# Half tiles of the output projection in pairs in a hybrid decoder step

## The chip, the cores and the metric

The kernel runs on one core of one Trainium2 chip. The metric is the device time of one execution in microseconds (us); three timed runs of the kernel before gave 2975.53, 2978.03 and 2979.44 us, median 2978.03. The engines are TensorE (PE, matmuls; its weight loads are listed apart as PEld), VectorE (DVE), ScalarE (ACT), GpSimd (POOL) and SyncE (SP), whose queue issues most DMAs. TensorE's clock has two levels here, 1.2 and 2.4 GHz; the profile gives the granted clock as a share of 2.4 GHz, so 0.50 and 1.00.

## The reference

One layer of a decoder trunk on 320 tokens: 256 of a prompt and 8 sequences of 8 new tokens each.

```
x += 0.5 * swiglu(rms_norm(x))                     # first feed-forward
xn = rms_norm(x); p = xn @ w_in                    # one input projection
a  = rms_norm(nsa(p)) * attn_gain                  # 1024 wide, sparse attention
h  = rms_norm(hgrn2(p)) * hg_gain * silu(gate)     # 8 heads x 128, gated linear recurrence
x += concat([a, h]) @ w_out                        # output projection, 2048 x 2048
x += 0.5 * swiglu(rms_norm(x))                     # second feed-forward

hgrn2 of the prompt, chunk by chunk of 64 tokens (4 chunks):
  o = (q*exp(b)) @ S + (masked q.k with decay) @ v
  S = exp(b_last) * S + (k*exp(b_last-b))^T @ v
hgrn2 of the samples: the same with one chunk of 8 tokens and a state for each of the 8 sequences
```

## The kernel before

Tokens lie along the free dimension: an activation tile is 128 channels by 320 tokens. A weight is split into a high and a low part in fp32r, an activation too, and each product is three matmuls (high x high, high x low, low x high).

The output projection is 32 half tiles: half tile i has 8 x 3 = 24 matmuls of 128x128 by 320 (`pe_out`, L1733). Half tiles 0 to 15 use the attention half of the input, ready early; 16 to 31 need the eight recurrence heads. So the first sixteen are spread over the recurrence as filler, and the other sixteen run behind it in one stretch. Half tile i needs its weight loaded (`out_load`, SP), its high part (`act_out`, ACT, tile `ohi`), its low part (`dve_out`, DVE, tile `olo`; two buffers each), and a PSUM bank, one of two, from which `dve_out_evict` adds it to `xt`.

The recurrence is written out in 20 beats; each engine walks the beats in its own program order, and semaphores tie the engines. There is no scheduler: the code order is the order on each engine.

- Even beats 0 to 8, chunk c = beat/2 (4 is the samples): PE does the scores (`pe_hgrn_scores`, L1757) and turns the keys (L1764). DVE masks the scores (`dve_masked`, tile `am`), ACT copies the turned keys (`act_keys`, L1811, tile `kst`).
- Odd beats 1 to 7: PE does the results (`pe_hgrn_results`): outputs (L1777, L1779) and then the state (L1784). It waits for both `am` and `kst` ahead of the first of them (L1770, L1771).
- Beats 10 to 17: one sample head each (`pe_head`): outputs (L1900, L1902), then the state of 8 sequences (L1911).
- Beats 12 to 19: the head's sum of squares (`pe_head_sum`, L1949), then the root on ACT, reciprocal and two scalings on DVE, the high part on ACT, the low part on POOL. The last of these, of head 7, is needed by the last three matmuls of half tile 16.

The table `OUT_AT` puts half tile b behind the work of beat b for beats 0 to 10, and half tiles 11 to 15 behind beats 12, 14, 17, 18 and 19. ACT and DVE make the parts of the next half tile in the same beat (L2001, L2045), and SP loads five ahead (L1115).

Of the kernel before, what the change touches and what calls it, by code (L numbers as in the profile page):

```python
# [49 lines left out]
N_OUT = 2 * KT  # L50
# [36 lines left out]
def build(nc, io, scr):  # L87
    ctx = ExitStack()
    with ctx:
# [989 lines left out]
            sp.dma_start(io["o_hgrn_sample"][0, :, h].rearrange("b d e -> d b e"), s0[h % SLOTS][:, :, :]  # L1079
                         ).then_inc(s[f"sn_out{h % SLOTS}"], 16)  # L1080

        OUT_AT = {**{b: b for b in range(11)}, 12: 11, 14: 12, 17: 13, 18: 14, 19: 15}
        BEAT_OF = {i: b for b, i in OUT_AT.items()}
        BEATS = 20

        def out_buffer(i):
# [2 lines left out]
        def out_load(sp, i):  # L1089
            if i < 4:  # L1090
                sp.wait_ge(s["lo_ready"], IN0 + N_IN + 3 + i // 2)
            else:
                sp.wait_ge(s["o_lo"], i - 3)
            sp.dma_start(oraw[:, out_buffer(i), :], io["w_mix_out"][i]).then_inc(s[f"o_raw{i % 4}"], 16)

        def mix_sync(sp):

            for i in range(2):
                out_load(sp, i)
            sp.wait_ge(s["s_o"], 4 * NB + 1)  # L1100
            sp.dma_start(xt[:, :, :], scr["x"]).then_inc(s["xt_ld"], 16)
            for i in range(2, 4):
                out_load(sp, i)
            sp.wait_ge(s["tile_done"], IN0 + N_IN + 2)
            for h in range(SLOTS):
                state_in(sp, h)
            for b in range(BEATS):
                if b == 9:
                    sp.wait_ge(s["h_st"], 4)
                    sp.dma_start(io["o_hgrn_prompt"][0, 0].rearrange("h d e -> d h e"), st[:, :, :]).then_inc(s["y_out"], 16)  # L1110
                if b >= 11 and b - 11 < HG:
                    state_out(sp, b - 11)
                if b >= 12 and SLOTS <= b - 12 + SLOTS < HG:
                    state_in(sp, b - 12 + SLOTS)
                if b in OUT_AT and OUT_AT[b] + 5 < N_OUT:  # L1115
                    i = OUT_AT[b]
                    if i == 0:
                        out_load(sp, 4)
                    out_load(sp, i + 5)
            for i in range(21, N_OUT):  # L1120
                out_load(sp, i)
            for k in range(SLOTS):
                sp.wait_ge(s[f"sn_out{k}"], 16 * (HG // SLOTS))
# [580 lines left out]
        def act_mixed_hi(act, x):  # L1704
            act.wait_ge(s["o_ap"], x + 1)
            act.activation(xh[:, x, :], mixed(x), ACT.Copy).then_inc(s["x_hi"], 1)
# [6 lines left out]
        def act_out(act, i):  # L1713
            act.wait_ge(s[f"o_raw{i % 4}"], 16 * (i // 4 + 1))
            if i >= 2:
                act.wait_ge(s["o_done"], i - 1)
            else:
                act.wait_ge(s["tile_done"], IN0 + N_IN + 2)
            act.activation(ohi[:, i % 2, :], oraw[:, out_buffer(i), :], ACT.Copy).then_inc(s["o_hi"], 1)

        def dve_out(dve, i):
            dve.wait_ge(s["o_hi"], i + 1)
            dve.tensor_tensor(olo[:, i % 2, :], oraw[:, out_buffer(i), :], ohi[:, i % 2, :].bitcast(F32), ALU.subtract
                              ).then_inc(s["o_lo"], 1)

        def dve_out_evict(dve, i):
            m = i % KT
            dve.wait_ge(s["o_done"], i + 1)
            if i == 0:
                dve.wait_ge(s["xt_ld"], 16)  # L1730
            dve.tensor_tensor(xt[:, m, :], xt[:, m, :], bank[i % 2][:, 0:T], ALU.add).then_inc(s["o_ev"], 1)

        def pe_out(pe, i):  # L1733
            pe.wait_ge(s["o_lo"], i + 1)
            if i >= 2:
                pe.wait_ge(s["o_ev"], i - 1)
            for k in range(8):
                x = 8 * (i // KT) + k
                if i % KT == 0:
                    pe.wait_ge(s["x_lo"], x + 1)  # L1740
                c = slice(k * P, (k + 1) * P)
                pe.matmul(bank[i % 2][:, 0:T], ohi[:, i % 2, c], xh[:, x, :], start=k == 0, stop=False)  # L1742
                pe.matmul(bank[i % 2][:, 0:T], ohi[:, i % 2, c], xl[:, x, :], start=False, stop=False)  # L1743
                mm = pe.matmul(bank[i % 2][:, 0:T], olo[:, i % 2, c], xh[:, x, :], start=False, stop=k == 7)  # L1744
            mm.then_inc(s["o_done"], 1)
# [222 lines left out]
        def mix_pe(pe):  # L1968
            pe_in(pe)
            pe.wait_ge(s["ev"], EV_IN)  # L1970
            pe.wait_ge(s["s_o"], 4 * NB + 1)
            pe_att_sums(pe)
            pe.wait_ge(s["hv_eva"], 3)
            pe.wait_ge(s["hv_evd"], 3)
            for b in range(BEATS):
                if b < 2 * (NC + 1):
                    if b % 2 == 0:
                        pe_hgrn_scores(pe, b // 2)
                    elif b // 2 < NC:
                        pe_hgrn_results(pe, b // 2)  # L1980
                elif b - 10 < HG:
                    pe_head(pe, b - 10)
                if b >= 12:
                    pe_head_sum(pe, b - 12)
                if b in OUT_AT:
                    pe_out(pe, OUT_AT[b])
            for i in range(KT, N_OUT):
                pe_out(pe, i)

        def mix_act(act):  # L1990
            act_in(act)
            act_out(act, 0)
            act.wait_ge(s["s_o"], 4 * NB + 1)
            act_att_squares(act)
            act.wait_ge(s["h_cum"], HG)
            act_decays(act, 0)
            act_carried(act, 0)
            for x in range(8):
                act_mixed_hi(act, x)
            for b in range(BEATS + 1):  # L2000
                if b in OUT_AT:  # L2001
                    act_out(act, OUT_AT[b] + 1)
                if b < 2 * (NC + 1):
                    if b % 2 == 0:
                        if b // 2 < NC:
                            act_decays(act, b // 2 + 1)
                        act_keys(act, b // 2)
                    elif b // 2 < NC:
                        act_carried(act, b // 2 + 1)
                    else:  # L2010
                        act.activation(flat(proj[:, T_HG:T_HG + HG, :]), flat(proj[:, T_HG:T_HG + HG, :]), ACT.Silu)
                if 0 <= b - 11 < HG:
                    act_head_square(act, b - 11)
                if 0 <= b - 12 < HG:
                    act_head_root(act, b - 12)
                if 0 <= b - 13 < HG:
                    act_mixed_hi(act, 8 + b - 13)
            for i in range(KT, N_OUT):
                if i + 1 < N_OUT:
                    act_out(act, i + 1)  # L2020
                if i > KT:
                    act_next_x(act, i - KT - 1)
# [7 lines left out]
        def mix_dve(dve):  # L2030
            link = Chain(dve, s["dve_chain"])
            dve_in(dve, link)
            link(dve.memset(am[:, :, :], 0.0))
            dve_out(dve, 0)
            dve.wait_ge(s["h_cum"], HG)
            dve_decays(dve, 0)
            dve_att_scale(dve)
            dve_decayed(dve, link, 0)
            for b in range(BEATS):
                if b < 2 * NC:  # L2040
                    if b % 2 == 0:
                        dve_decays(dve, b // 2 + 1)
                    else:
                        dve_decayed(dve, link, b // 2 + 1)
                if b in OUT_AT:  # L2045
                    i = OUT_AT[b]
                    if i:
                        dve_out_evict(dve, i - 1)
                    dve_out(dve, i + 1)
                if b < 2 * (NC + 1):  # L2050
                    if b % 2 == 0:
                        dve_masked(dve, b // 2)
                    elif b // 2 < NC:
                        dve_results(dve, link, b // 2)
                if 0 <= b - 10 < HG:
                    dve_head(dve, link, b - 10)
                if 0 <= b - 12 < HG:
                    dve_head_scale(dve, link, b - 12)
            for i in range(KT, N_OUT):
                dve_out_evict(dve, i - 1)  # L2060
                if i + 1 < N_OUT:
                    dve_out(dve, i + 1)
                if i >= KT + 2:
                    dve_split_x(dve, 2, i - KT - 2)
            dve_out_evict(dve, N_OUT - 1)
            for m in (KT - 2, KT - 1):
                dve_split_x(dve, 2, m)
# [248 lines left out]
```

## Time and profile before

| | us |
|---|---|
| median of three runs | 2978.03 |
| the profiled execution | 2977.91 |
| its span | 2976.1 |
| TensorE busy in the span | 2914.7 (98%) |
| VectorE busy | 1478.0 (50%) |
| ScalarE busy | 969.4 (33%) |

The times in the rows count from the start of the span. The 20 beats run from 1785.33 to 1975.43 us, 190.10 us in all; half tile 17 starts at 1975.43. In that stretch the mean granted clock is 0.76, in the 53.06 us behind it 1.00. A stretch of the windows view gives for each engine its busy time and the number of its instructions, and then the granted clock, the DMA share and GB/s. In the chain of waits each row is a start, a duration and what the chain went through then.

### The profile page before, as it was taken

Reading aid. Unit: us, or ns where it says so; the run is one execution under the profiler, and the core shown is the slowest. Engines: PE = TensorE matmul, PEld = TensorE weight load, DVE = VectorE, ACT = ScalarE, POOL = GpSimd, SP = SyncE. Lnnn points to the kernel's source line nnn. Section 1 sums busy time; section 2 is a strip of 40 time slices with the busy share of each in tenths; the row PEclk is TensorE's granted clock in tenths of the full one; section 3 lists DMA queues with packets and bytes.
Section 4 is the critical chain, followed back from the end, with each engine's and each line's share of the span. In section 5 each row is a group of like instructions: output and inputs, shape, how many; then the busy total and the mean of one; then the engine's idle time right before and its main releaser. Section 6 shows DMA issues by size and latency. Waiting matters only on the chain.

```text
span 2976.1 us, 46764 instructions
## 1 busy us (share of the span) xinstructions
PE 2914.7 (98%) x18952; PEld 2760.0 (93%) x18952; DVE 1478.0 (50%) x1828; ACT 969.4 (33%) x1097; POOL 130.5 (4%) x193
## 2 busy tenths in 40 slices
PE   8999999999999999999999989999999999999999
PEld 5788999999999999998888878789999999999999
DVE  4424444434444444456566667575444434444433
ACT  3423232222232334334332253234333223222222
POOL 2110000000000000110000000120000000000000
PEclk9999999999999999999999997789999999999999
DMA  8364555455455454542336651335545455455454
GB/s 214 100 196 121 147 155 155 127 151 173 142 155 145 127 166 142 199 159 101 104 119 212 213 170 55 112 114 163 154 142 151 125 146 172 146 150 154 116 149 139
DMA packets 637320, 437.45 MB, mean 147 GB/s; under 512 B 20109, under 2 KB 621901, under 8 KB 629661
## 3 DMA queue, kind: packets, MB, share of 16 engines
q1 hardware_dynamic: 634210, 419.13, 47.0%
q0 software_dynamic: 2608, 13.71, 1.5%
q10 hardware_dynamic: 380, 2.93, 0.3%
q8 instruction: 83, 1.36, 0.2%
q14 instruction: 39, 0.32, 0.0%
HBM read 422.33 MB, written 21.65 MB: 149 GB/s over the span
## 4 chain that ended last, share of the span: by engine, by line
PE 95%; DVE 3%; ACT 1%; issue 1%; DMA 0%; POOL 0%; ACTq 0%; DVEq 0%
PE bank L410 21%; PE bank L411 21%; PE bank L412 21%; PE bank L746 4%; PE bank L748 4%; PE bank L747 4%; PE bank L671 2%; PE bank L673 2%; PE bank L672 2%; PE bank L1366 2%; PE bank L1742 1%; PE bank L1743 1%; PE bank L1744 1%; PE bank L1195 1%; PE bank L1911 1%; PE bank L2197 1%
## 5 line engine op out<-in xcount | busy, mean ns | idle before, releaser
L410 PE MATMUL bank<-xh,whi 128*128 128x320 f32 x2816 | 871.7, 310 | 1.4 <-DVE wlo L324 1.4
L411 PE MATMUL bank<-xl,whi 128*128 128x320 f32 x2816 | 871.1, 309 | 0.0
L412 PE MATMUL bank<-xh,wlo 128*128 128x320 f32 x2816 | 871.1, 309 | 0.0
L324 DVE TENSOR_TENSOR wlo<-wraw,whi 128x2048 fp32r<-128x2048 f32 (+1 forms) x305 | 612.5, 2008 | 487.4 <-ACT whi L320 485.7
L320 ACT ACTIVATE whi<-wraw 128x2048 fp32r<-128x2048 f32 (+1 forms) x305 | 513.1, 1682 | 718.5 <-PE bank L412 718.5
L410 PEld LDWEIGHTS bank<-xh,whi 128*128 128x128 f32 x2816 | 529.7, 188 | 2.0 <-issue 1.9
L411 PEld LDWEIGHTS bank<-xl,whi 128*128 128x128 f32 x2816 | 529.7, 188 | 0.0
L412 PEld LDWEIGHTS bank<-xh,wlo 128*128 128x128 f32 x2816 | 529.5, 188 | 0.0
L410 PE MATMUL bank<-hh,whi 128*128 128x320 f32 x1408 | 436.8, 310 | 9.1 <-DVE hl L378 9.1
L411 PE MATMUL bank<-hl,whi 128*128 128x320 f32 x1408 | 436.4, 310 | 0.0
L412 PE MATMUL bank<-hh,wlo 128*128 128x320 f32 x1408 | 436.3, 310 | 0.0
L410 PEld LDWEIGHTS bank<-hh,whi 128*128 128x128 f32 x1408 | 265.5, 189 | 10.2 <-DVE hl L378 10.2
L746 PE MATMUL bank<-xh,whi 128*128 128x320 f32 (+1 forms) x848 | 272.4, 321 | 2.4 <-DVE wlo L731 1.3
L412 PEld LDWEIGHTS bank<-hh,wlo 128*128 128x128 f32 x1408 | 265.5, 189 | 0.0
L411 PEld LDWEIGHTS bank<-hl,whi 128*128 128x128 f32 x1408 | 265.5, 189 | 0.0
L748 PE MATMUL bank<-xh,wlo 128*128 128x320 f32 (+1 forms) x848 | 263.7, 311 | 0.0
L747 PE MATMUL bank<-xl,whi 128*128 128x320 f32 (+1 forms) x848 | 263.6, 311 | 0.0
L340 ACT ACTIVATE sg<-tg 128x320 f32<-128x320 f32 x88 | 41.6, 472 | 450.0 <-DVE tg L362 449.9
L746 PEld LDWEIGHTS bank<-xh,whi 128*128 128x128 f32 (+1 forms) x848 | 160.0, 189 | 27.1 <-issue 24.1
L726 ACT ACTIVATE whi<-wraw 128x2048 fp32r<-128x2048 f32 x52 | 99.4, 1912 | 251.5 <-PE bank L748 245.0
L362 DVE TENSOR_TENSOR tg<-bank,rs 128x320 f32<-128x320 f32 x88 | 43.3, 492 | 242.6 <-PE bank L412 242.6
L747 PEld LDWEIGHTS bank<-xl,whi 128*128 128x128 f32 (+1 forms) x848 | 160.1, 189 | 0.7
(338 smaller groups left out, 3036.0 us busy)
## 6 DMA issues: line engine op xcount, KB each, us to landing
wraw<-in_w_ffn_gate_up SPq DMA_DIRECT2D x176, 1024.0 KB, 5.4
wraw<-in_w_ffn_down SPq DMA_DIRECT2D x128, 704.0 KB, 4.5
wraw<-in_w_mix SPq DMA_DIRECT2D x52, 1024.0 KB, 5.0
pages<-in_cache_cmp SPq DMA_DIRECT2D x128, 128.0 KB, 2.1
oraw<-in_w_mix_out SPq DMA_DIRECT2D x32, 512.0 KB, 3.3
k_sel<-in_slc_k SPq DMA_DIRECT2D x64, 128.0 KB, 2.0
s_v<-in_slc_v SPq DMA_DIRECT2D x64, 128.0 KB
o_win_sample<-in_state_win_kv POOLq DMA_DIRECT2D x8, 1008.0 KB, 15.6
```

The costliest lines, as they stand in the source:

```text
L320: act.activation(whi[:, a % 2, 0:size], wraw[:, a % RAW, 0:size], ACT.Copy).then_inc(s["hi_ready"], 1)
L324: dve.tensor_tensor(wlo[:, a % 2, 0:size], wraw[:, a % RAW, 0:size], whi[:, a % 2, 0:size].bitcast(F32), ALU.subtract).then_inc(s["lo_read ...
L410: pe.matmul(b, whi[:, a % 2, c], h[:, kk, :], start=first, stop=False)
L411: pe.matmul(b, whi[:, a % 2, c], lo_[:, kk, :], start=False, stop=False)
L412: mm = pe.matmul(b, wlo[:, a % 2, c], h[:, kk, :], start=False, stop=end)
L671: pe.matmul(bank[b0 + et][:, :], w1h[:, j, r, e], hi, start=(j, r) == (0, 0), stop=False)
L672: pe.matmul(bank[b0 + et][:, :], w1h[:, j, r, e], lo, start=False, stop=False)
L673: mm = pe.matmul(bank[b0 + et][:, :], w1l[:, j, r, e], hi, start=False, stop=(j, r) == (7, 1))
L726: act.activation(whi[:, g % 2, 0:size], wraw[:, a % 2, 0:size], ACT.Copy).then_inc(s["hi_ready"], 1)
L746: pe.matmul(o, whi[:, g % 2, c], xh[:, k, :], start=k == 0, stop=False)
L747: pe.matmul(o, whi[:, g % 2, c], xl[:, k, :], start=False, stop=False)
L748: mm = pe.matmul(o, wlo[:, g % 2, c], xh[:, k, :], start=False, stop=k == KT - 1)
```

## The change

Half tiles 0 to 15 run two at a time. The table names the beat of each pair's first half tile: one pair behind the results of each chunk (beats 1, 3, 5, 7), one in beat 9, and one behind two or three sample heads (beats 12, 15, 18). No half tile runs in the even beats 0 to 8, nor in 10, 11, 14, 17 and 19. On ACT and DVE the parts for the first half tile of the next pair are made at the end of a pair's beat, those for the second at the start of the beat after it; the sum in beat 19 has no half tile behind it any more. The number and size of the matmuls stay as they were.

```
-        OUT_AT = {**{b: b for b in range(11)}, 12: 11, 14: 12, 17: 13, 18: 14, 19: 15}
+        PAIR_AT = {1: 0, 3: 2, 5: 4, 7: 6, 9: 8, 12: 10, 15: 12, 18: 14}
...
-                if b in OUT_AT:
-                    pe_out(pe, OUT_AT[b])
+                if b in PAIR_AT:
+                    pe_out(pe, PAIR_AT[b])
+                    pe_out(pe, PAIR_AT[b] + 1)
...
             act_out(act, 0)
+            act_out(act, 1)
...
-                if b in OUT_AT:
-                    act_out(act, OUT_AT[b] + 1)
+                if b - 1 in PAIR_AT and b < BEATS - 1:
+                    act_out(act, PAIR_AT[b - 1] + 3)
...
+                if b in PAIR_AT:
+                    act_out(act, PAIR_AT[b] + 2)
...
-                if b in OUT_AT:
-                    i = OUT_AT[b]
-                    if i:
-                        dve_out_evict(dve, i - 1)
-                    dve_out(dve, i + 1)
+                if b - 1 in PAIR_AT and b < BEATS - 1:
+                    dve_out_evict(dve, PAIR_AT[b - 1] + 1)
+                    dve_out(dve, PAIR_AT[b - 1] + 3)
...
+                if b in PAIR_AT:
+                    dve_out_evict(dve, PAIR_AT[b])
+                    dve_out(dve, PAIR_AT[b] + 2)
```

In the order of instructions the lines of this region count one higher after the change. On PE, chunk 1, from the last part of the scores to the first work behind them, before (L1757 scores, L1764 turned keys, L1742 a half tile; the names in brackets are the semaphores waited for):

```order
L1757 MATMUL bank<-dq,dk 64x16 [waits s_h_mul2]
L1757 MATMUL bank<-dq,dk 64x16 x7
L1764 MATMUL bank<-ident,ks 64x128 [waits s_h_kst,s_h_ks]
L1764 MATMUL bank<-ident,ks 64x128 x7
L1742 MATMUL bank<-xh,ohi 128x320 [waits s_o_ev,s_o_lo]
```

And the same place after (L1778 and L1780 are the outputs of the results):

```order
L1758 MATMUL bank<-dq,dk 64x16 [waits s_h_mul2]
L1758 MATMUL bank<-dq,dk 64x16 x7
L1765 MATMUL bank<-ident,ks 64x128 [waits s_h_kst,s_h_ks]
L1765 MATMUL bank<-ident,ks 64x128 x7
L1778 MATMUL bank<-am,vt 128x64 [waits s_h_o,s_h_st,s_h_kst,s_h_am]
L1780 MATMUL bank<-qi,st 128x64
```

The results, with their wait for the masked scores and the copied keys, now follow the turned keys at once; a half tile stood between.

On DVE, the end of the beats, before (L1731 adds a half tile to `xt`, L1723 is a low part, L1960 to L1965 scale a head, the last group head 7):

```order
L1731 TENSOR_TENSOR xt<-xt,bank 128x320
L1723 TENSOR_TENSOR olo<-oraw,ohi 128x1024
L1960 RECIPROCAL ors_h<-ort_h 128x320
L1963 SCALAR_TENSOR_TENSOR proj<-proj,gain_hg,ors_h 128x320
L1965 TENSOR_TENSOR proj<-proj 128x320
L1731 TENSOR_TENSOR xt<-xt,bank 128x320
L1723 TENSOR_TENSOR olo<-oraw,ohi 128x1024
L1960 RECIPROCAL ors_h<-ort_h 128x320
L1963 SCALAR_TENSOR_TENSOR proj<-proj,gain_hg,ors_h 128x320
L1965 TENSOR_TENSOR proj<-proj 128x320
```

And after:

```order
L1961 RECIPROCAL ors_h<-ort_h 128x320
L1964 SCALAR_TENSOR_TENSOR proj<-proj,gain_hg,ors_h 128x320
L1966 TENSOR_TENSOR proj<-proj 128x320
L1732 TENSOR_TENSOR xt<-xt,bank 128x320
L1724 TENSOR_TENSOR olo<-oraw,ohi 128x1024
L1961 RECIPROCAL ors_h<-ort_h 128x320
L1964 SCALAR_TENSOR_TENSOR proj<-proj,gain_hg,ors_h 128x320
L1966 TENSOR_TENSOR proj<-proj 128x320
```

Head 6 is scaled ahead of the work for the last pair, head 7 behind it, and the second half tile of that pair is added after head 7.

## Rows read from the trace of the kernel before

**Rows 1.** The page: the chain that ended last, by engine.

```profile
PE 95%; DVE 3%; ACT 1%; issue 1%; DMA 0%; POOL 0%; ACTq 0%; DVEq 0%
```

**Rows 2.** Windows by stage: length, busy PE, PEld, DVE, ACT, POOL; PEclk, DMA.

```profile
1785.33:1794.08 8.75, 6.47 (x72) 5.85 (x73) 8.61 (x16) 1.72 (x7) 4.43 (x5) 0.50 0.14 56
1806.18:1830.95 24.77, 24.77 (x169) 22.63 (x168) 16.21 (x35) 6.57 (x15) 0.00 (x0) 0.72 0.13 44
1830.95:1852.83 21.88, 21.88 (x169) 20.08 (x168) 13.37 (x25) 6.46 (x15) 0.00 (x0) 0.84 0.16 49
1852.83:1876.14 23.31, 23.31 (x169) 21.35 (x168) 11.27 (x16) 5.47 (x9) 5.03 (x2) 0.78 0.15 46
1876.14:1885.26 9.12, 9.12 (x73) 8.86 (x73) 4.02 (x5) 5.45 (x6) 0.00 (x0) 1.00 0.42 119
1885.26:1966.26 81.00, 79.48 (x311) 57.35 (x311) 52.42 (x61) 16.41 (x28) 16.39 (x12) 0.68 0.37 112
1966.26:1975.43 9.17, 8.01 (x52) 7.33 (x50) 7.94 (x11) 3.81 (x6) 2.86 (x3) 1.00 0.28 105
1975.43:2028.49 53.06, 53.06 (x360) 52.80 (x360) 38.95 (x43) 28.51 (x45) 16.32 (x15) 1.00 0.46 148
```

**Rows 3.** The chain of waits in the chunks: start, duration, engine, tile, line.

```profile
1798.77 1.93 PE bank L1777 x16
...
1809.01 1.00 PE bank L1764 x8
...
1814.61 0.36 PE bank L1779 x2
...
1817.45 0.62 PE bank L1777 x2
...
1821.15 3.71 PE bank L1784 x16
1824.86 0.56 PE bank L1742
...
1870.72 0.56 PE bank L1742
```

**Rows 4.** ACT's timeline: the copies of the turned keys, chunks 0 and 1.

```profile
1795.67 1.05 ACT L1811 ACTIVATE kst<-bank 64x512 f32<-64x512 f32 x2
...
1810.19 1.07 ACT L1811 ACTIVATE kst<-bank 64x512 f32<-64x512 f32 x2
```

**Rows 5.** Windows from a half tile's end to the clock's next fall.

```profile
1813.45:1816.40 2.95, 2.95 (x18) 2.41 (x17) 1.66 (x4) 1.68 (x3) 0.00 (x0) 1.00 0.00 0
...
1885.26:1888.29 3.03, 3.03 (x21) 2.63 (x21) 1.18 (x2) 2.31 (x2) 0.00 (x0) 1.00 0.46 166
1934.78:1942.90 8.12, 7.20 (x43) 5.28 (x42) 5.11 (x6) 1.24 (x3) 2.16 (x2) 1.00 0.22 66
```

**Rows 6.** Windows of heads 0, 2, 3 and 4 with their sums, and half tile 13.

```profile
1885.26:1890.47 5.21, 5.21 (x23) 2.97 (x22) 2.98 (x4) 2.78 (x3) 0.00 (x0) 0.79 0.42 130
1902.28:1911.19 8.91, 8.91 (x26) 5.83 (x25) 5.56 (x8) 0.00 (x0) 1.89 (x1) 0.50 0.57 179
1915.21:1920.95 5.74, 5.74 (x25) 3.32 (x25) 2.61 (x4) 0.00 (x0) 0.00 (x0) 0.83 0.07 22
1920.95:1930.15 9.20, 9.20 (x25) 6.12 (x26) 8.01 (x10) 2.19 (x4) 2.71 (x2) 0.50 0.58 171
1957.84:1962.37 4.53, 4.53 (x26) 4.53 (x25) 3.23 (x4) 0.89 (x2) 0.88 (x1) 0.76 0.38 116
```

**Rows 7.** The chain of waits at the heads' sums and end.

```profile
1909.82 1.36 PE bank L1949 x2
...
1969.49 2.07 DVE ors_h L1960
...
1974.15 1.24 DVE olo L1723
```

More of the change, by code:

```diff
@@ L1080, in state_out @@
                          ).then_inc(s[f"sn_out{h % SLOTS}"], 16)
-        OUT_AT = {**{b: b for b in range(11)}, 12: 11, 14: 12, 17: 13, 18: 14, 19: 15}
-        BEAT_OF = {i: b for b, i in OUT_AT.items()}
+        PAIR_AT = {1: 0, 3: 2, 5: 4, 7: 6, 9: 8, 12: 10, 15: 12, 18: 14}
         BEATS = 20
@@ L1114, in mix_sync @@
                     state_in(sp, b - 12 + SLOTS)
-                if b in OUT_AT and OUT_AT[b] + 5 < N_OUT:
-                    i = OUT_AT[b]
[L1117 to L1120, printed above, removed]
+                if b == 0:
+                    out_load(sp, 4)
+                    out_load(sp, 5)
+                if b in PAIR_AT:
+                    out_load(sp, PAIR_AT[b] + 6)
+                if b - 1 in PAIR_AT:
+                    out_load(sp, PAIR_AT[b - 1] + 7)
+            for i in range(22, N_OUT):
                 out_load(sp, i)
@@ L2034, in mix_dve @@
             dve_out(dve, 0)
+            dve_out(dve, 1)
             dve.wait_ge(s["h_cum"], HG)
@@ L2044, in mix_dve @@
                         dve_decayed(dve, link, b // 2 + 1)
-                if b in OUT_AT:
-                    i = OUT_AT[b]
-                    if i:
-                        dve_out_evict(dve, i - 1)
-                    dve_out(dve, i + 1)
+                if b - 1 in PAIR_AT and b < BEATS - 1:
+                    dve_out_evict(dve, PAIR_AT[b - 1] + 1)
+                    dve_out(dve, PAIR_AT[b - 1] + 3)
                 if b < 2 * (NC + 1):
@@ L2058, in mix_dve @@
                     dve_head_scale(dve, link, b - 12)
+                if b in PAIR_AT:
+                    dve_out_evict(dve, PAIR_AT[b])
+                    dve_out(dve, PAIR_AT[b] + 2)
             for i in range(KT, N_OUT):
```

## The prediction

> **What bounds the kernel now.** I read the page's chain first: 95% of it is PE [rows 1], so a microsecond matters only if PE waits longer or its matmuls run slower. Then the windows by stage [rows 2]. In the chunks PE is busy for the whole of each window, 24.77, 21.88 and 23.31 us, yet the granted clock is only 0.72 to 0.84; over the heads it is 0.68. Where half tiles run alone, from 1975.43, it is 1.00: 15 half tiles in 53.06 us, 3.54 us each. So in the beats there is little idle time to win; what can move is the time at the lower clock, and waits that half tiles hide today.
>
> The prices at either level are in the chain [rows 3]: a pair of output matmuls of the results is 0.36 us at 1.00 and 0.62 at 0.50, so the 16 pairs of one chunk (eight heads, two lines) take 5.8 or 9.9 us. The state part takes 3.71 us at the lower clock, half of that, 1.86, at the higher. The half tile behind the results starts at the lower clock: it takes 6.1 us in chunk 1 (1824.86 to 1830.95) and 5.4 in chunk 3 (1870.72 to 1876.14); with 5.0 in chunk 2, whose start is not shown, the mean is 5.5. Every chunk thus pays one fall and one rise already.
>
> **The change part by part.** All 32 half tiles stay. I take the shift of half tile 17's start, 1975.43, since everything behind it is as before. The sum is made against the profiled execution (2977.91 us; span 2976.1, 1.8 us outside it), 0.1 us off the median.
>
> *Chunk 0.* Half tile 0 stands today between the turned keys and the results. Without it PE goes from the keys, done by about 1794.4, to the results, which wait for ACT's copy of the keys; that ends at 1795.67 + 1.05 = 1796.7 [rows 4], and DVE's masks are earlier, since one low part was moved ahead of them. So the results start at 1796.8, 1.9 us earlier than today's 1798.7 [rows 3]. But the clock is 0.50 there [rows 2], and it was half tile 0 that ran ahead of its rise. The outputs then take about twice 1.93, 3.7 us, and the state 3.71: 1804.2. The pair follows, 5.5 + 3.54 = 9.0: 1813.2. Today the scores of chunk 1 start at 1806.18, so +7.0. If the clock were high throughout (1.93 + 1.86 + 7.1 from 1796.8) it would be 1807.7, +1.5; if the whole first half tile took twice 3.54, +8.6. I take +7.0, because PE is nearly idle there.
>
> *Chunks 1 to 3.* Let T be the end of the second half tile of a pair. ACT's queue after T is the same as today: one high part, the exponentials of the next chunk, the copy. Today T is 1806.18 for chunk 1, and the copy ends at 1810.19 + 1.07 = 1811.26 [rows 4], T + 5.1. The turned keys end at 1810.0 [rows 3], T + 3.8. Half tile 2 hides these 1.3 us today; now PE waits for them, and behind PE's wait stand the results, the pair and the next scores. DVE's masks come in time: its adding and its low part for the pair now stand ahead of them, but wait on the same half tile's end. Both weight parts of the second half tile are made during the scores, so a pair isn't torn apart.
>
> How long the outputs take depends on when the clock falls. Today it falls between 2.95 and 8.12 us after a half tile's end, three of seven cases shown [rows 5]. Scores and keys of 3.6 us behind a half tile kept 1.00 each time, but another half tile came next. In the new order the outputs run from T + 5.1 to T + 10.9 if the clock holds: even the longest of the seven falls short of that. I take the middle of 3.6 and 8.1, T + 5.9: 0.8 us at the higher clock and the rest at the lower, 0.8 + (5.0/5.8) x 9.9 = 9.3 us. One chunk is then 5.1 + 9.3 + 3.7 + 5.5 + 3.5 = 27.1 us, three are 81.3, today 69.96: +11.3. With outputs wholly at 1.00 it is 23.6, +0.9 in all; with 9.9 and a half tile of 6.1 it is 28.3, +14.9.
>
> *Beats 8 and 9.* Today there is already a pair here, half tiles 8 and 9, behind the keys of the samples. Nothing moves: 9.12 us, 0.
>
> *Heads, to the sum of head 7.* Today 81.00 us with five half tiles [rows 2]; after, with six. By windows over single heads [rows 6]: head 0 5.21; head 1, now without a half tile ahead, at the lower clock 8.91 less a sum of 1.36 [rows 7], 7.55; head 2 and a sum 8.91; a pair 4.53 + 3.54 = 8.07; head 3 and a sum, behind a pair as behind a half tile today, 5.74; head 4 and head 5 with sums 9.20 each; a pair 8.07; head 6 as head 3, 5.74; head 7 9.20; the sum of head 6 1.36; a pair 8.07. Together 86.3, +5.3. If head 5 went at the price of head 3 and the lone sum at half, it would be +1.2; if heads 3 and 6 went at that of head 4, and the pairs' first half tiles took 5.5, +15.1.
>
> *End.* Today half tile 15 stands behind the last sum and covers the chain of head 7; from that sum's start to half tile 17 it is 9.17 us [rows 2]. Half tile 15 is counted above, so only half tile 16 is left as cover. From head 7's reciprocal to half tile 17 the chain takes 1975.43 - 1969.49 = 5.9 us [rows 7]. Ahead of it stand the sum, 0.7, and a root on ACT; today, with DVE occupied, 3.2 us pass from the sum to the reciprocal. Between 0.7 and 3.2 I take 1.3: 7.2 us, -2.0 (bounds -2.6 and 0). In these 7.2 us PE works some 4.2 and waits some 3 in two pieces. A wait next to little work is where I expect the clock to fall again; half tile 17 would then cost 5.5 instead of 3.54. Three chances in four: +1.5 (0 to 2.0).
>
> Moved DMAs cost nothing: the loads of half tiles still go out as soon as a buffer is read, at least a pair ahead, and the state loads of heads 4 to 7 wait on SP behind one low part more but have whole heads of time. The added early part of half tile 1 falls into ACT's and DVE's waits for attention's end.
>
> Sum: 7.0 + 11.3 + 0 + 5.3 - 2.0 + 1.5 = +23.1; 2977.9 + 23.1 = 3001. Bounds together +1.0 and +42.
>
> **The rule that speaks for pairs.** Today's pair 8 and 9, at 1.00 for 9.12 us [rows 2], is followed by a fall 3.03 us after its end, within head 0 [rows 5]; a single half tile got 2.95 to 8.12. The Trainium skill, in "TensorE: Matmul & The Clock Gate", section "Loop structure matters more than you think", says that the loop nest decides whether matmuls stay warm, and that dense TensorE work should follow on itself. By that rule, two half tiles together would carry the higher clock further than one; no run here shows that, and the row above speaks against it.
>
> **Rivals.**
> - *The higher clock lasts over the results and heads behind a pair* (not slower). It decides if the clock is still 1.00 at T + 10.9. A chunk would be 5.1 + 5.8 + 1.86 + 7.08 = 19.8, three of them -10.4; with chunk 0 at +7.0, heads +5.3 and the end -0.5 the time is 2979. Were all heads at head 3's price as well (5.21 + 7 x 5.74 + 3 x 7.08 = 66.6, -14.4), 2960. For it: rows at 1.00 exist behind each half tile. Against it: the pair in the trace bought no more than a single. 6%.
> - *Only the waits count.* The clock falls no earlier within the results than today, outputs take the 6.8 us that they average now (periods of 23.3 less keys, half tiles and state), heads lose least. Chunks 5.1 + 6.8 + 3.7 + 5.5 + 3.5 = 24.6, +3.9; 7.0 + 3.9 + 1.2 - 2.0 = +10: 2988. For it: a pair leaves the scores at 1.00. Against it: the added 1.3 us of idle time. 18%.
> - *The clock also comes back later.* Outputs at 9.9, first half tiles 6.1, heads 3 and 6 slow: 8.6 + 14.9 + 12 - 0.5 = +35: 3013. For it: less dense work stands ahead of each pair. 10%.
>
> **How the numbers follow.** My forecast, 3001 us, has 66%. The range 2989 to 3010 takes in most of it and half of the second rival, and leaves out the first and the worst of the third. Less than about 0.2%, 6 us, cannot be told from no change here. Only the first rival ends under 2984: half of its 6% as no change, half as faster, and 2% more for no change from the low bounds: faster 3%, same 5%, slower 92%.
>
> **What would show it.** Right: PE waits about 1.3 us ahead of each chunk's first L1778, released by ACT's copy; the windows of the chunks at 26 to 28 us with a granted clock under today's; head 1 at about 7.6 us and 0.50; two PE waits of 1 to 2.5 us around half tile 16. Wrong: a granted clock of 1.00 through a chunk's outputs, results that start at the end of the keys, or chunk windows under 24 us.

## The result, and the profile after

The changed kernel takes 3000.20 us (median of 4 runs, 2998.58 to 3003.39); the kernel before took 2977.94 beside it (4 runs, 2975.53 to 2979.44). The ratio is 1.0073, 95% interval 1.0061 to 1.0085: 22 us slower. The profiled execution took 3003.39 us, its span 3001.6.

The page's chain of the changed kernel, which answers to [rows 1], has hardly changed:

```profile
PE 95%; DVE 3%; ACT 1%; issue 1%; DMA 0%; ACTq 0%; DVEq 0%
```

So the loss has to be looked for in PE's own time. The windows by stage of the changed kernel answer to [rows 2], with chunk 0 cut into two (columns: length, busy PE, PEld, DVE, ACT, POOL, granted clock, share and GB/s of the DMA engines):

```profile
1787.76:1796.86 9.10, 6.82 (x72) 5.78 (x72) 8.96 (x17) 1.87 (x7) 4.43 (x5) 0.50 0.43 158
1796.86:1815.93 19.07, 16.64 (x80) 16.25 (x80) 10.21 (x25) 3.98 (x8) 0.00 (x0) 0.61 0.01 1
1815.93:1843.50 27.57, 26.22 (x170) 23.74 (x169) 14.42 (x32) 6.68 (x15) 0.00 (x0) 0.69 0.11 39
1843.50:1870.90 27.40, 26.19 (x169) 23.66 (x168) 14.21 (x29) 6.46 (x15) 0.00 (x0) 0.69 0.11 39
1870.90:1898.30 27.40, 26.19 (x169) 23.67 (x169) 10.78 (x18) 5.59 (x9) 4.20 (x2) 0.69 0.10 39
1898.30:1907.42 9.12, 9.12 (x74) 8.86 (x73) 4.02 (x5) 6.70 (x6) 0.00 (x0) 1.00 0.55 172
1907.42:1991.96 84.54, 84.54 (x336) 62.30 (x336) 55.79 (x65) 16.57 (x28) 16.37 (x12) 0.68 0.37 112
1991.96:1999.29 7.33, 4.47 (x29) 3.80 (x27) 4.97 (x7) 2.78 (x5) 2.04 (x3) 1.00 0.21 74
1999.29:2053.88 54.59, 54.59 (x360) 54.32 (x360) 38.98 (x43) 28.48 (x45) 16.32 (x15) 0.97 0.44 145
```

Each chunk from 1 to 3 is one stretch of 27.4 to 27.6 us at a granted clock of 0.69, in which PE idles 1.2 to 1.35 us; in [rows 2] the same stretches had no idle time, 0.72 to 0.84 and 21.9 to 24.8 us. That is where most of the time went. The heads cost 3.5 us more, the end 1.8 less.

What happens within a chunk is seen when chunk 1 of the changed kernel is cut at its parts (scores, keys and wait; outputs; state; pair):

```profile
1815.93:1821.11 5.18, 3.83 (x74) 3.54 (x73) 5.08 (x14) 4.96 (x13) 0.00 (x0) 1.00 0.38 136
1821.11:1830.47 9.36, 9.36 (x33) 7.59 (x33) 3.39 (x8) 0.66 (x2) 0.00 (x0) 0.54 0.09 36
1830.47:1834.18 3.71, 3.71 (x18) 3.49 (x17) 1.82 (x2) 0.00 (x0) 0.00 (x0) 0.50 0.00 0
1834.18:1843.50 9.32, 9.32 (x50) 9.13 (x49) 4.12 (x9) 1.06 (x1) 0.00 (x0) 0.75 0.02 4
```

The scores run at 1.00, the outputs nearly all at 0.50 (0.54 on average), the state at 0.50, and the pair begins at 0.50 and ends at 1.00. The wait is in the timeline of chunk 1 (start, duration, engine, line, operation, tile, shapes, count; in brackets the idle time ahead and what the profile puts it down to):

```profile
1818.69 1.07 PE L1765 MATMUL bank<-ident,ks 128*64 128x128 f32 x8
...
1819.49 0.88 DVE L1861 TENSOR_TENSOR am<-bank,caus 16x128 f32<-16x128 f32 x4
1819.94 1.07 ACT L1812 ACTIVATE kst<-bank 64x512 f32<-64x512 f32 x2
...
1821.11 0.40 PE L1778 MATMUL bank<-am,vt 64*128 64x64 f32 x2 [1.35 <-DVE am L1861]
```

The label names DVE's masks, but they end at 1819.49 + 0.88 = 1820.37, 0.74 us before PE goes on. ACT's copy of the keys ends at 1819.94 + 1.07 = 1821.01, 0.1 us before it. PE waits here for several semaphores, and by these times the last of them is ACT's; the label is wrong here.

Windows of the changed kernel from the end of a pair to the clock's next fall, for chunks 1 and 2 and for heads 0 and 3, answer to [rows 5]:

```profile
1815.93:1822.02 6.09, 4.74 (x78) 4.31 (x78) 5.92 (x17) 5.62 (x14) 0.00 (x0) 0.98 0.46 167
1843.50:1849.33 5.83, 4.62 (x78) 4.14 (x77) 5.73 (x17) 5.40 (x14) 0.00 (x0) 0.98 0.46 163
...
1907.42:1910.77 3.35, 3.35 (x22) 2.70 (x22) 2.59 (x4) 1.53 (x2) 0.00 (x0) 0.96 0.43 157
1936.97:1941.49 4.52, 4.52 (x24) 3.19 (x24) 3.19 (x5) 1.42 (x2) 0.00 (x0) 0.97 1.02 274
```

They end a little behind the fall: a granted clock of 0.96 to 0.98 means that some 0.25 us of each were at 0.50. So the clock fell 5.5 to 5.9 us behind a pair in the chunks and 3.1 to 4.3 behind one at the heads. The kernel before had 2.95 to 8.12 us in the three rows of [rows 5], and a shorter one that [rows 5] does not show, behind half tile 10:

```profile
1896.26:1898.50 2.24, 2.24 (x19) 2.15 (x18) 0.00 (x0) 1.06 (x1) 0.00 (x0) 1.00 0.00 0
```

So a pair, 7.2 us of dense matmuls or more, carries the clock no further than the single half tiles of before did, 2.24 to 8.12 us.

### The profile page after: what moved, and what is told of

The parts are those of the page before. It is cut to its first block, busy times and chain, and to the rows that moved or that the text cites. A ratio compares the mean times of both kernels' runs of the same rounds, so it can differ in the third digit from the quotient of the medians.

```text
span 3001.6 us, 46767 instructions
## 1 busy us (share of the span) xinstructions
PE 2933.4 (98%) x18952; PEld 2777.0 (93%) x18952; DVE 1477.1 (49%) x1828; ACT 969.9 (32%) x1097; POOL 128.7 (4%) x193
## 3 DMA queue, kind: packets, MB, share of 16 engines
q8 instruction: 83, 1.36, 0.2%
## 4 chain that ended last, share of the span: by engine, by line
PE 95%; DVE 3%; ACT 1%; issue 1%; DMA 0%; ACTq 0%; DVEq 0%
PE bank L410 21%; PE bank L412 21%; PE bank L411 21%; PE bank L746 4%; PE bank L748 4%; PE bank L747 4%; PE bank L671 2%; PE bank L673 2%; PE bank L672 2%; PE bank L1367 2%; PE bank L1743 1%; PE bank L1744 1%; PE bank L1745 1%; PE bank L1196 1%; PE bank L1912 1%
## 5 line engine op out<-in xcount | busy, mean ns | idle before, releaser
L746 PEld LDWEIGHTS bank<-xh,whi 128*128 128x128 f32 (+1 forms) x848 | 160.5, 189 | 27.1 <-issue 24.1
```

The lines of the kernel that those rows point to most:

```text
L746: pe.matmul(o, whi[:, g % 2, c], xh[:, k, :], start=k == 0, stop=False)
```

## The experiments

The theory: the chunks lose most, because a wait of 1.3 us and then light matmuls follow the scores at once, so that the clock is low for nearly all of the outputs and the state; heads and end together lose little. The rivals: the loss is the wait and the order of work alone; or it sits behind the heads; or any dense work near the results would have brought the clock back. In three kernels (e3, e7, e8) matmuls are added whose product nothing reads. Each kernel was timed beside the kernel before, and ratios are against that.

**e1: single half tiles in beats 0 to 9, pairs only behind heads.**

```diff
-        PAIR_AT = {1: 0, 3: 2, 5: 4, 7: 6, 9: 8, 12: 10, 15: 12, 18: 14}
+        SINGLE_AT = {b: b for b in range(10)}
+        PAIR_AT = {12: 10, 15: 12, 18: 14}
...
```

> Beats 0 to 9 as before the change (one half tile behind each piece), the heads in pairs as after it. My theory (the beats of the chunks carry the loss: by the two traces +7.3 us in chunk 0 and +12.4 in chunks 1 to 3, the heads +3.5, the end -1.8 and half tiles behind it +1.5): about 3 us over before, 2981. Rival (pairs behind heads cost as much as those in the chunks, each rise of the clock coming later): +10 us or more, 2988 and up.

Measured: 2981.95 us, before 2978.73; ratio 1.0012 (1.0003 to 1.0022). The windows of chunks 1 to 3 of e1:

```profile
1805.94:1830.74 24.80, 24.80 (x172) 22.66 (x172) 16.19 (x35) 6.57 (x15) 0.00 (x0) 0.72 0.13 44
1830.74:1852.63 21.89, 21.89 (x171) 20.09 (x172) 13.37 (x25) 6.46 (x15) 0.00 (x0) 0.84 0.14 49
1852.63:1875.94 23.31, 23.31 (x169) 21.31 (x170) 11.28 (x16) 5.47 (x9) 5.03 (x2) 0.78 0.13 46
```

They are those of before to 0.03 us, at the same granted clock. The pairs behind heads and the new end cost 3.2 us together.

**e2: pairs in the chunks, single half tiles behind heads.**

```diff
-        PAIR_AT = {1: 0, 3: 2, 5: 4, 7: 6, 9: 8, 12: 10, 15: 12, 18: 14}
+        PAIR_AT = {1: 0, 3: 2, 5: 4, 7: 6, 9: 8}
+        SINGLE_AT = {10: 10, 12: 11, 14: 12, 17: 13, 18: 14, 19: 15}
...
```

> Beats 0 to 9 in pairs as after the change, the heads with single half tiles as before. My theory: +7.3 + 12.4 = 19.7 us over before, 2998, with PE waiting 1.2 to 1.4 us in each chunk and outputs of 9.4 us. Rival (pairs behind heads are the loss): at most +12, 2990.

Measured: 2997.43 us, ratio 1.0067 (1.0050 to 1.0084), 18.7 us over before. 18.7 + 3.2 = 21.9, and the whole change is 22.3: the halves add up, and the pairs in the chunks are six sevenths of the loss. Chunks 1 and 2 of e2:

```profile
1814.51:1840.67 26.16, 24.80 (x172) 22.56 (x172) 14.41 (x33) 6.68 (x15) 0.00 (x0) 0.74 0.13 41
1840.67:1868.09 27.42, 26.20 (x171) 23.66 (x172) 14.22 (x29) 6.46 (x15) 0.00 (x0) 0.69 0.11 39
```

Chunk 2 is as in the changed kernel. Chunk 1, with the same order and the same wait of 1.36 us, is 1.4 us shorter: by the lengths of the matmuls the clock fell 7.7 us after the pair's end, in place of 5.9. The place of the fall thus differs between executions, and the time of a single chunk with it.

**e3: the wait of chunks 1 to 3 filled with nine matmuls.**

```diff
             tr.then_inc(s["h_kt"], 1)
+            if 1 <= c < NC:
+                pe.wait_ge(s["o_ev"], 2 * c - 1)
+                for k in range(9):
+                    pe.matmul(bank[0][:, 0:T], xh[:, 0, 0:P], xh[:, 1, :], start=True, stop=True)
```

> The changed kernel; in chunks 1 to 3, in the 1.2 us in which PE waits ahead of the results, nine matmuls of 128x320 whose result is thrown away (9 x 0.147 = 1.3 us). Theory A (PE's idle time is what lets the clock fall before the outputs): the outputs come back to the 6.8 us that they took before instead of 9.5, 8 us less than the changed kernel, 2992. Rival B (the order alone, light work following light work, lowers it): outputs stay at 9.4 or so, the time within 3 us of 3000.

Measured: 2993.21 us, ratio 1.0054 (1.0038 to 1.0071), 7.0 us less than the changed kernel (5.7 by the two ratios). Chunks 1 and 2 of e3:

```profile
1812.47:1838.64 26.17, 26.14 (x179) 23.90 (x178) 14.41 (x32) 6.68 (x15) 0.00 (x0) 0.74 0.12 41
1838.64:1863.27 24.63, 24.63 (x179) 22.58 (x178) 14.23 (x29) 6.46 (x15) 0.00 (x0) 0.79 0.13 43
```

The results start when they did, so the work in the wait saves no waiting; what it saves is time at the lower clock. Chunks 1 to 3 take 76.9 us, 5.5 less than in the changed kernel and 4.0 less than in e2; chunk 1 alone, at 0.74, is no better than that of e2. The nine matmuls do not keep the clock up to the end of the outputs: it falls 7.7 to 8.9 us after the pair's end, where without them it was 5.5 to 5.9 in the changed kernel and 5.3 to 7.7 in e2. With the wait filled, the kernel is still 14.5 us over before.

**e7: three dense matmuls behind each head's outputs, the wait left as it is.**

```diff
+                pe.wait_ge(s["o_ev"], 2 * c - 1)
             for h in range(HG):
...
+                if c:
+                    for k in range(3):
+                        pe.matmul(bank[0][:, 0:T], xh[:, 0, 0:P], xh[:, 1, :], start=True, stop=True)
```

> The changed kernel; in chunks 1 to 3 three matmuls of 128x320, thrown away, behind each head's two output matmuls: 24 in a chunk, 3.5 us of extra work at the higher clock. Theory (the lower clock is the price, not the number of instructions): with dense matmuls in between the clock stays at 1.00; outputs 5.8 + 3.5 = 9.3 us as now, state 1.9 instead of 3.8, pair 7.1 instead of 9.3: 4 us less in each chunk, 12 in all, 2988, in spite of 72 more matmuls. Rival (the clock is not what outputs, state and pair cost): +10.6 us, 3011.

Measured: 3019.10 us, ratio 1.0140 (1.0123 to 1.0157). The theory had said 2988 and is plainly wrong here; even the rival's 3011 was too low. The window of chunk 1 of e7:

```profile
1813.21:1846.34 33.13, 31.78 (x195) 27.86 (x196) 14.41 (x33) 6.68 (x15) 0.00 (x0) 0.69 0.09 33
```

And its timeline of PE some 1.8 us into the results:

```profile
1820.11 0.68 PE L1786 MATMUL bank<-xh 128*128 128x320 f32 x3
1820.72 0.52 PE L1779 MATMUL bank<-am,vt 64*128 64x64 f32 x2
1821.18 0.69 PE L1781 MATMUL bank<-qi,st 128*128 128x64 f32 x2
1821.62 1.15 PE L1786 MATMUL bank<-xh 128*128 128x320 f32 x3
```

The same three matmuls take 0.68 us at 1820.11 and 1.15 at 1821.62. The clock falls in between, 7.8 us after the pair's end; in chunks 2 and 3 it falls 5.4 and 5.0 us after it. That is no later than without these matmuls. So the mixture, though it began at the higher clock, did not delay the fall, and for the rest of the results it does not bring the clock back. Dense work placed behind the wait comes too late here.

**e8: both, the filled wait of e3 and the dense matmuls of e7.** The diff is those two together.

> The changed kernel with both additions of matmuls that are thrown away: nine in the wait ahead of the results, three behind each head's output matmuls (33 in a chunk). Theory (the wait took the clock down first; without it the dense matmuls hold it): outputs 9.3 us at 1.00, state 1.9, pair 7.1; a chunk 5.1 + 9.3 + 1.9 + 7.1 = 23.4 instead of 27.5, 2988. Rival (the mixture is too light whatever comes before): about 3019 again.

Measured: 2988.68 us, ratio 1.0034 (1.0022 to 1.0047). Chunks 1 and 2 of e8:

```profile
1812.39:1836.52 24.13, 24.09 (x203) 21.41 (x202) 14.41 (x32) 6.68 (x15) 0.00 (x0) 1.00 0.13 45
1836.52:1860.57 24.05, 24.05 (x203) 21.41 (x202) 14.23 (x29) 6.46 (x15) 0.00 (x0) 1.00 0.12 44
```

The clock is 1.00 throughout, in chunk 3 too (24.04 us). Against e7, nine matmuls more in each of three chunks make the kernel 30 us faster, and they stand in the wait. So there are two causes, and either is enough: with the wait filled, the light outputs still bring the clock down, only later (e3); with the outputs thinned by dense work, the clock falls behind the wait as it did (e7); e8 takes away both. In e8 a mixture of light and dense matmuls holds the clock that it starts with, and in e7 it does not lift one that has fallen. The nine matmuls in the wait are dense, so these runs do not tell apart whether it is the idle time that must go or dense work that must stand there; light matmuls in the wait were not tried.

**e5: the kernel before, with the half tiles of beats 1, 3, 5 and 7 cut into eight pieces, one behind each head's outputs.** The half tile ahead of the results stays, so there is no wait. If e8 is read rightly, useful work can do what the thrown-away matmuls did.

```diff
+            pe_out_wait(pe, 2 * c + 1)
             for h in range(HG):
...
+                pe_out_part(pe, 2 * c + 1, h)
...
-                if b in OUT_AT:
+                if b in OUT_AT and b not in (1, 3, 5, 7):
                     pe_out(pe, OUT_AT[b])
```

> The kernel before the change; in chunks 0 to 3 the half tile behind the results is not run behind them but cut into eight pieces of three matmuls, one behind each head's output matmuls. No work added, and the half tile ahead of the results stays as cover, so PE enters them at 1.00. Theory (light matmuls let the clock fall; dense ones between them hold it): outputs 5.8 + 3.5 us at 1.00, state 1.9, no half tile at the lower clock; a chunk 3.6 + 3.7 + 9.3 + 1.9 = 18.5 instead of 23.3, 14 us less in all, 2964. Rival (half a mixture is still too light, as it was in the run with dense matmuls in the changed order): outputs and pieces at the lower clock, 9.9 + 6.4, up to 2 us more a chunk, 2985.

Measured: 2969.15 us (10 runs), before 2978.55; ratio 0.9967 (0.9957 to 0.9976): faster, by 9 of the 14 us expected. The windows of chunks 0 to 2 of e5:

```profile
1787.92:1811.33 23.41, 21.13 (x155) 18.15 (x156) 17.86 (x35) 7.03 (x16) 4.43 (x5) 0.77 0.18 67
1811.33:1830.34 19.01, 19.01 (x171) 16.57 (x172) 14.42 (x31) 7.01 (x15) 0.00 (x0) 1.00 0.17 57
1830.34:1850.90 20.56, 20.56 (x172) 17.86 (x172) 14.31 (x31) 6.90 (x15) 0.00 (x0) 0.92 0.15 52
```

Chunk 1 takes 19.01 us at 1.00, where before took 24.77. Chunks 2 and 3 take 20.56 and 20.57 at 0.92, and here the expectation of 18.5 was too low: no whole half tile stands behind the results any more, the scores follow the light state part, and the clock falls towards their end and comes back within the next half tile. The outputs of chunks 1 to 3 all run at the higher clock. Chunk 0 takes 2.6 us longer than the 20.85 of before: its outputs ran at the higher clock as they were, 1.93 us [rows 3], so that cutting only costs, 0.3 us for each of the eight pieces. A piece and a head's outputs together take 1.22 us in chunk 1, while by themselves they are 0.73 (two pairs at 0.36) and 0.44 (an eighth of 3.54). Why a piece costs more in chunk 0 was not looked into.

**e10: e5 with chunk 0 left as it was.** The cut shows the difference from e5.

```diff
-                pe_out_part(pe, 2 * c + 1, h)
+                if c:
+                    pe_out_part(pe, 2 * c + 1, h)
...
-                if b in OUT_AT and b not in (1, 3, 5, 7):
+                if b in OUT_AT and b not in (3, 5, 7):
```

> As the interleaved chunks, but chunk 0 as before the change: its outputs have one short matmul pair a head and stayed at 1.00 anyway, and cutting half tile 1 into them made the stretch from the results to the next scores 9.95 us instead of 7.5. Theory: 2.5 us less than the interleaved chunks, 2967. Rival (the pieces are what keeps 1.00 into chunk 1): 2972 or more.

Measured: 2963.10 us (5 runs, 2960.47 to 2965.67), before 2978.86; ratio 0.9948 (0.9933 to 0.9962). This beats both kernels, and the expected 2967. Its chunks 0 to 3:

```profile
1787.84:1808.65 20.81, 18.54 (x153) 17.41 (x153) 20.40 (x43) 5.96 (x15) 4.43 (x5) 0.74 0.21 75
1808.65:1827.66 19.01, 19.01 (x169) 16.57 (x168) 11.74 (x24) 7.62 (x16) 0.00 (x0) 1.00 0.16 57
1827.66:1846.67 19.01, 19.01 (x169) 16.57 (x168) 14.22 (x31) 6.91 (x15) 0.00 (x0) 1.00 0.16 56
1846.67:1867.27 20.60, 20.60 (x170) 17.99 (x169) 12.98 (x19) 5.58 (x9) 5.03 (x2) 0.92 0.15 52
```

Chunks 1 to 3 take 58.6 us, in place of 69.96 before and 82.4 after, with the same half tiles and results. In chunk 3 the clock falls behind the scores, nearly as in e5; in chunk 2, this time, it does not. The chunks make 11.3 of the 15.8 us. Another 3.2 stand in the heads, whose code was not touched: 77.75 us to the last sum in this profile, 81.00 before.

**e6: e5, and half tiles 10 to 13 cut in the same way into the outputs of heads 0, 2, 4 and 7.**

```diff
+        HEAD_OUT = {h: OUT_AT[h + 10] for h in range(8) if h + 10 in OUT_AT}
...
+                if h in HEAD_OUT:
+                    pe_out_part(pe, HEAD_OUT[h], b)
...
```

> As the interleaved chunks, and half tiles 10 to 13 cut up in the same way within the outputs of heads 0, 2, 4 and 7. Theory (a mixture holds a high clock but doesn't bring a low one back): a mixed head that is entered at 0.50, behind a head without a half tile, costs more than a half tile by itself: heads +5 us or more against the interleaved chunks alone. Rival (the mixture also lifts it): heads 2 us per half tile less, -8.

Measured: 2985.23 us, ratio 1.0023 (1.0013 to 1.0032), 16 us over e5. The window of the heads of e6 from the clock's fall to its next rise:

```profile
1888.61:1967.11 78.50, 78.50 (x223) 54.81 (x222) 42.05 (x49) 10.45 (x21) 12.83 (x10) 0.50 0.31 94
```

PE is busy all the time and stays at 0.50 for 78.5 us. Head 0, mixed and entered at 1.00, ran wholly at the higher clock; the fall came in head 1, which has no pieces. Heads 2, 4 and 7 are mixed too, and the clock stays low. Behind heads, whole half tiles did lift the clock, and in pieces they don't: e7's finding again, with useful work.

**e9: e5, and half tiles 10 to 14 in 40 pieces, five to each head.** Their weight parts are made, and their weights loaded, in other beats than before.

```diff
+                if b in (1, 4, 7):
+                    pe_spread(pe, 5 * h + (1, 4, 7).index(b))
...
+                pe_spread(pe, 5 * h + 3 + k)
...
```

> The interleaved chunks, and half tiles 10 to 14 cut into 40 pieces, five in each sample head, three within its outputs and two in its state part; half tile 15 stays behind the last sum. Theory (every stretch mixed, entered at 1.00 from half tiles 8 and 9, holds it): a head 2.25 + 1.9 + 0.7 and 5 x 0.44 us, 7.1, eight of them 57 instead of 81 us; with the chunks 2964 - 24 = 2940. Rival (mixed heads fall to 0.50 anyway and stay there, since no stretch is dense enough to lift them): 8 x (7.9 + 1.4 + 4.0) = 106 us, 2989.

Measured: 2998.56 us, ratio 1.0045 (1.0013 to 1.0076), against the 2940 of the theory: a miss of 59 us. Ten executions run from 2968.19 to 3004.18, far apart for this kernel, and go with the mean granted clock: 0.984 at 2968.19 and 2969.17, 0.970 at 3004.10 and 3004.18. In the profiled one (2994.47) the heads lie at the lower clock from its fall on:

```profile
1888.11:1980.27 92.16, 91.89 (x250) 59.53 (x248) 44.77 (x54) 14.10 (x25) 13.12 (x10) 0.50 0.33 92
```

Here the fall comes in head 1, which is mixed as head 0 is, and no wait stands ahead of it. So a mixture does not always hold a clock that is high when it starts. By their mean clocks, other executions of the same program lost it for a shorter or a longer time; even the fastest is 28 us above the 2940 of the theory, in which the clock holds to the end. What decides this in an execution was not found.

**e4: the changed kernel, with half tile 15 behind the last sum again.**

```diff
+        LAST = 14
...
-                    pe_out(pe, PAIR_AT[b] + 1)
+                    if PAIR_AT[b] != LAST:
+                        pe_out(pe, PAIR_AT[b] + 1)
+                if b == BEATS - 1:
+                    pe_out(pe, LAST + 1)
```

> The changed kernel, with half tile 15 taken out of its pair and run behind the last head's sum. Theory (it covers the chain of head 7, so PE waits 1.2 us instead of 2.9 around half tile 16 and the clock stays at 1.00 behind it): 1.7 + 1.5 = 3 us less, 2997. Rival (the chain ends later with it, or the clock falls all the same): 3000 as it is.

Measured: 2996.27 us, ratio 1.0065 (1.0049 to 1.0081). PE's timeline around half tile 16 of e4:

```profile
1991.97 0.42 PE L1744 MATMUL bank<-xh,ohi 128*128 128x320 f32 x1 [1.27 <-POOL xl L1712]
...
1993.24 0.41 PE L1744 MATMUL bank<-xh,ohi 128*128 128x320 f32 x1 [0.56 <-DVE olo L1725]
```

The first wait shrinks from 2.29 to 1.27 us, so half tile 15 does cover the chain of head 7. But the granted clock in e4 still fell behind it, to 0.52 from 1993.91 to 1997.32. The gain of 3.9 us against the changed kernel (2.4 by the ratios) points the right way; the intervals of both ratios overlap, so its size stays open, and so does what makes the clock fall there.

## Why the prediction was right

The forecast was 3001 us, and 3000.2 was measured; the likeliest case was the one that came, by the mechanism that was forecast. That the sum came to 1 us is luck in part, as shown below. By its steps, from the two profiled executions:

| step | forecast | measured |
|---|---|---|
| chunk 0, to the next scores | +7.0 | 28.17 - 20.85 = +7.3 |
| chunks 1 to 3 | +11.3 | 82.37 - 69.96 = +12.4 |
| beats 8 and 9 | 0 | 9.12 both, 0 |
| heads to the last sum | +5.3 | 84.54 - 81.00 = +3.5 |
| end, to half tile 17 | -2.0 | 7.33 - 9.17 = -1.8 |
| clock behind the wait | +1.5 | 54.59 - 53.06 = +1.5 |
| sum | +23.1 | +23.0 (before rounding) |

The profiled execution is 25.5 us over that of before: 23.0 by these steps, and 2.4 ahead of the first scores, which start at 1787.76 and not 1785.33. Of the change, only the early parts of half tile 1 on ACT and DVE lie there, and they are not seen to cost anything: in the six profiles that have them the scores start at 1783.63 to 1787.76, in the six without at 1785.09 to 1787.92. The medians differ by 22.3.

*Chunk 0.* The results start 1.83 us earlier (1.9 forecast), at the lower clock. The +7.3 is of one execution: the same code takes 26.9 to 27.0 us in the profiles of e2, e3, e7 and e8, +6.1, since the first half tile of the pair comes to the higher clock sooner there.

*Chunks.* T is the end of a pair. The results, put at T + 5.1, start at T + 5.18 in chunk 1. The fall of the clock, put at T + 5.9, came at about T + 5.9, 5.6 and 5.5: the step that decided the size, and it held. It was the middle of a range 4.5 us wide, with no row that spoke for the middle, and in chunk 1 of e2 the fall came at T + 7.7; so that it came within 0.4 us in three chunks is luck, while a fall within the outputs, at the price read from [rows 3], is not. The reading of today's falls was also off: the text takes them as 2.95 to 8.12 us, and one was 2.24. The lower bound that the middle used, 3.6, does not hang on it.

The outputs took 9.36 us in chunk 1 for 9.3, the state 3.71 for 3.7. The pair is the part mis-sized: 9.32, 9.26 and 9.18 for 9.0. Its first half tile spends 4.3 to 4.7 us at the lower clock, the single ones of before 2.9 to 5.5, 4.1 on the mean. Over three chunks that is 0.8 of the 1.1 us missed.

e2 and e8 confirm the mechanism apart from this trace: the chunks alone lose 18.7 us (18.3 forecast), and with the clock held at 1.00 through the results a chunk takes 24.1 us although 33 matmuls were added to it.

*Heads.* Windows of the changed kernel: heads 0 and 1, head 2 with a sum, the pair behind it, head 3 with a sum:

```profile
1907.42:1912.61 5.19, 5.19 (x25) 3.50 (x24) 3.04 (x4) 1.53 (x2) 0.00 (x0) 0.80 0.54 202
1912.61:1920.15 7.54, 7.54 (x25) 5.32 (x23) 2.64 (x4) 1.75 (x2) 1.89 (x1) 0.50 0.23 70
1920.15:1929.05 8.90, 8.90 (x26) 5.83 (x25) 3.89 (x6) 0.00 (x0) 1.89 (x1) 0.50 0.40 118
1929.05:1936.97 7.92, 7.92 (x50) 7.73 (x48) 4.94 (x6) 1.59 (x2) 0.00 (x0) 0.88 0.03 5
1936.97:1942.46 5.49, 5.49 (x26) 3.30 (x25) 4.17 (x6) 1.42 (x2) 0.00 (x0) 0.89 1.05 291
```

Head 1 without its half tile was put at 7.55 and took 7.54. The three pairs were put at 8.07 each by one row of half tile 13, and took 7.92, 7.41 and 7.42: 1.5 of the 1.8 us by which this term was too large. One row was too little for a duration that hangs on when the clock rises.

*End.* PE's timeline of the changed kernel at half tiles 16 and 17:

```profile
1998.02 0.41 PE L1743 MATMUL bank<-xh,ohi 128*128 128x320 f32 x1 [2.29 <-POOL xl L1711]
...
1999.29 0.63 PE L1743 MATMUL bank<-xh,ohi 128*128 128x320 f32 x1 [0.57 <-DVE olo L1724]
1999.71 0.47 PE L1744 MATMUL bank<-xl,ohi 128*128 128x320 f32 x1
```

And of the kernel before, where half tile 15 stood ahead of half tile 16:

```profile
1974.17 0.42 PE L1742 MATMUL bank<-xh,ohi 128*128 128x320 f32 x1 [0.61 <-POOL xl L1710]
1975.43 0.42 PE L1742 MATMUL bank<-xh,ohi 128*128 128x320 f32 x1 [0.55 <-DVE olo L1723]
```

Only the first wait has grown, to 2.29 us; the second, 0.57, is smaller than the 1 to 2.5 us forecast and stood there before. Half tile 17 begins at the lower clock, as three chances in four said. That the wait causes this fall is only argued: in e4, with 1.0 us less of waiting, it fell as well; with the 0.61 and 0.55 us of before it did not.

*The rivals.* The higher clock did not last over the results. The prediction read a rule of the Trainium skill ("TensorE: Matmul & The Clock Gate", "Loop structure matters more than you think": matmuls stay warm when they follow each other without a wait) as speaking for pairs; the section says nothing of pairs, and the falls behind them, after 3.1 to 5.9 us, and e2 show that here a pair does not carry the clock further. "Only the waits count" fails on the chunks' 27.4 us against its 24.6, and "comes back later" on the half tiles behind heads. The upper bound of the sum is a slip: its terms add up to +40.6, not +42; neither the range nor a chance was worked out from it. The prediction left one thing out: the loss isn't the price of pairs as such, but of a wait followed by light work with no dense work in it, and e8 and e10 show that the same outputs run wholly at 1.00 if dense work stands ahead of them without a wait and is spread among them.

## What to carry to other kernels

Where PE is always busy but the granted clock is low, look for stretches of small matmuls, and for a short wait ahead of them. In these chunks dense work put between them kept the clock only when the wait was covered too (e8), and came too late once the clock had fallen (e7). Dense work that is there anyway can be spread over light work that starts at the higher clock (e10, 16 us faster), but it has to be measured over many executions: the mixed heads of e9 lost the clock for very different times in executions of one program. Leave it in one piece where the clock is low already, as behind the heads, since only whole half tiles brought it back there. Cut no stretch that already runs well: in e5 each piece costs 0.05 us in chunk 1 (1.22 less 0.73 and 0.44) and 0.3 in chunk 0.

## What the runs showed that was not expected

- Adding 27 matmuls made a kernel 30 us faster (e7 3019.10, e8 2988.68).
- In e6 the granted clock stayed at 0.50 for 78.5 us with PE busy for all of them. In e8 a mixture of dense and light matmuls ran at 1.00 through three chunks; in e7 the same mixture behind a wait of 1.2 to 1.35 us did not.
- e9 spread over 36 us between executions of one program, along with its mean granted clock (0.970 to 0.984).
- The profile put PE's wait down to DVE's masks, 0.74 us after they had ended; the copy on ACT was the later one.
